# Cumulative decay rows: selector matmuls on TensorE, or a broadcast through device memory

**Profile.** The page is one execution under the profiler, slowest core; times in us unless marked ns, Lnnn a source line. Parts: engine busy times, 40 slices in busy tenths (PEclk is TensorE's granted clock), DMA queues, the critical chain, the costliest instruction groups (busy, mean ns, idle before and its releaser), DMA issues.

```text
span 3185.8 us, 49997 instructions; the slowest of 8 cores (3177.6 to 3185.8 us)
## 1 busy us (share of the span) xinstructions
PE 3030.3 (95%) x15832; PEld 1445.7 (45%) x16142; DVE 1651.5 (52%) x2605; ACT 1295.9 (41%) x2722; POOL 445.9 (14%) x836
## 2 busy tenths in 40 slices
PE   6999989999999989999999989999999999999997
PEld 2444445444444444444444444444444444444443
DVE  3877886666622356666321556665223566662114
ACT  4576655555411135555211245554111355551011
POOL 2111111111111101111111101111111111111111
PEclk9999999999999999999999999999999999999999
DMA  9988996878899988788999978778999888788996
GB/s 209 173 149 157 182 155 120 139 128 132 140 183 183 173 174 146 123 138 133 168 184 171 177 159 145 125 132 143 185 181 173 171 143 141 131 131 147 160 173 145
DMA packets 154191, 495.38 MB, mean 155 GB/s; under 512 B 17232, under 2 KB 17488, under 8 KB 153936
## 3 DMA queue, kind: packets, MB, share of 16 engines
q0 software_dynamic: 116496, 423.81, 79.1%
q1 hardware_dynamic: 37440, 68.35, 7.9%
HBM read 899.07 MB, written 16.78 MB: 287 GB/s over the span
## 4 chain that ended last, share of the span: by engine, by line
PE 62%; DVE 18%; issue 8%; ACT 7%; DMA 3%; SPq 1%; DVEq 1%; ACTq 0%
PE ps L628 51%; DVE sb_cacc L1154 6%; PE ps L647 4%; PE ps L631 3%; DMA sb_ybuf<-x_all 2%; DMA out<-sb_yac 1%; ACT sb_dec L962 1%; DVE sb_scT L1246 1%; DVE sb_xdec L1184 1%; ACT sb_dec L977 1%; ACT sb_cacc L877 1%; DVE sb_ybuf L1277 1%; DVE sb_yac L1260 1%; ACT L995 1%; DVE sb_hT L1035 1%
## 5 line engine op out<-in xcount | busy, mean ns | idle before, releaser
L628 PE MATMUL ps<-sb_hT,sb_ring 128*128 128x512 bf16 x7254 | 1683.4, 382 | 22.7 <-DVE sb_cbs L1228 7.7
L628 PEld LDWEIGHTS ps<-sb_hT,sb_ring 128*128 128x128 bf16 x7440 | 723.9, 98 | 869.4 <-issue 44.0
L542 POOL DMA_DIRECT2D sb_ring<-wn x808 | 429.3, 533 | 2683.6 <-PE ps L631 2322.4
L1154 DVE SCALAR_TENSOR_TENSOR sb_cacc<-sb_xpre,sb_cols,sb_cacc 128x512 f32<-128x512 f32 x672 | 503.0, 750 | 303.0 <-ACT sb_cacc L877 253.1
L628 PE MATMUL ps<-sb_ybuf,sb_ring 128*128 128x512 bf16 x1887 | 433.2, 379 | 2.4 <-DVE sb_ybuf L1277 0.7
L1131 DVE TENSOR_TENSOR sb_dec<-sb_dec,ps 128x512 f32<-128x512 f32 x128 | 88.1, 688 | 597.8 <-PE ps L631 597.8
L628 PE MATMUL ps<-sb_vm,sb_ring 128*128 128x512 bf16 x1638 | 380.9, 382 | 10.1 <-DVE sb_vm L1137 7.2
L894 ACT ACTIVATE sb_dec<-ps,sb_cols 128x512 f32<-128x512 f32 x128 | 88.0, 687 | 690.4 <-PE ps L631 690.3
L628 PEld LDWEIGHTS ps<-sb_ybuf,sb_ring 128*128 128x128 bf16 x1920 | 187.6, 98 | 228.1 <-issue 2.5
L628 PEld LDWEIGHTS ps<-sb_vm,sb_ring 128*128 128x128 bf16 x1680 | 163.8, 98 | 202.9 <-issue 15.3
L647 PE MATMUL ps<-sb_ring,sb_hT 128*128 128x512 bf16 x992 | 233.9, 386 | 12.9 <-DVE sb_cbs L1228 5.9
(11 more groups left out here) (204 smaller groups left out, 2510.8 us busy)
## 6 DMA issues: line engine op xcount, KB each, us to landing
sb_ring<-wn POOLq DMA_DIRECT2D x808, 512.0 KB, 8.3
sb_ybuf<-x_all SPq DMA_DIRECT2D x80, 256.0 KB, 16.0
sb_xt<-x_all SPq DMA_DIRECT2D x24, 256.0 KB, 8.6
out<-sb_e SPq DMA_DIRECT2D x24, 256.0 KB, 3.5
out<-sb_yac SPq DMA_DIRECT2D x24, 256.0 KB, 2.6
sb_gz<-x_all SPq DMA_DIRECT2D x16, 256.0 KB, 9.3
sb_cacc<-x_all SPq DMA_DIRECT2D x12, 256.0 KB, 5.8
sb_xpre<-x_all SPq DMA_DIRECT2D x9, 256.0 KB, 8.5
```

The source lines that it names most:

```text
L542: e.dma_start(out=ring[:, i % NSLOT, :], in_=wn[block_of(name, n)]).then_inc(*on("w%d" % (i % NSLOT), WEIGHTS[i], by=16))
L628: e.matmul(pb(b), lhsT=wv[:, kc, :], rhs=rhs[kc], start=(kc == 0), stop=False)
L1154: e.scalar_tensor_tensor(out=cacc[:, m % NCA, :], in0=xpre[:, m % NCV, t:t + 512], scalar=cols[:, C_CW + 32 * t + ci:C_CW + 32 * t + ci + ...
```

**Starting point.**

- time, median of 3 runs: 3189.47 us (3188.37 to 3648.56)
- the profiled execution: 3187.36 us, span 3185.8 us
- PE busy: 3030.3 us, 95%
- DVE busy: 1651.5 us, 52%
- ACT busy: 1295.9 us, 41%
- weight queue: 423.81 MB, 79.1% of the DMA engines' time
- sync queue: 68.35 MB, 7.9%

**Task.**

```python
a_cum = jnp.cumsum(adt, axis=2)              # per chunk of 128 positions, 32 heads in 8 groups of 4
seg = a_cum_t[..., :, None] - a_cum_t[..., None, :]
decay = jnp.where(causal, jnp.exp(seg), 0)
scores = cb[:, :, :, None] * decay           # cb = C.B within the chunk, per group
y_diag = einsum(scores, x)
y_off = einsum(cm, prev) * jnp.exp(a_cum)    # prev: the state that enters the chunk
# x, B and C come from a causal convolution over 4 positions of h @ w_in;
# then gated norm, two branch projections, sigmoid gates, an output projection, a residual and a norm
```

**Modification.** The cumulative decay, now float32 on 32 partitions, is stored to device memory once in each main pass (`as`). For each group one DMA (`br`) reads its four rows of 2 KB and writes them to all 128 partitions of `dec`, 1 MB. ScalarE takes exp(a_cum) from it in four half-partition pieces (`ee`) and then turns it in place into the differences (`re`). The selector matmuls, the tables that they use and the three-way split of `acT` on VectorE are gone. The C halo matmuls move into pass 4, ahead of the C projection and on its weights, with the last four columns of pass 3 kept in `hlast`. The first matmuls of the b0, b1 and o projections wait tile by tile. The beats of several units move.

```diff
-    return 24.0 * p if p < 4 else 99.0 + 176.0 * (p - 4)
+    return 24.0 * p if p < 4 else 97.0 + 176.0 * (p - 4)
...
-        if p == 3:
-            pl.put(t + 2.9, "ch", p, g)
...
+        if p == 4:
+            pl.put(t + 3.95, "ch", p, g)
+            pl.put(t + 4.95, "cx", p, g)
...
-        pl.put(t + 8.2, "cm", p, g)
+        pl.put(t + 9.0, "cm", p, g)
+        pl.put(t + 2.8 if g or p > 4 else t + 6.0, "br", p, g)
+        pl.put(t + 7.6, "ee", p, g)
         for hl in range(4):
-            pl.put(t + 9.2 + 0.5 * hl, "sg", p, g, hl)
-            pl.put(t + 9.5 + 0.5 * hl, "re", p, g, hl)
-        for j in range(2):
-            pl.put(t + 11.2 + 0.01 * j, "eb", p, g, j)
-        pl.put(t + 12.0, "ex", p, g)
+            pl.put(t + 8.3 + 0.7 * hl, "re", p, g, hl)
+        pl.put(t + 11.4, "ex", p, g)
...
+                elif u[0] == "as":
+                    e.wait_ge(*at("at0", p))
+                    e.dma_start(out=acd[p - 4], in_=acT[:]).then_inc(*on("as", p, by=16))
+                elif u[0] == "br":
+                    if g:
+                        e.wait_ge(*at("sm", p, g - 1))
+                    else:
+                        e.wait_ge(*at("as", p))
+                        ...
+                    e.dma_start(out=dec[:], in_=acd[p - 4][4 * g:4 * g + 4].unsqueeze(0).broadcast_to([128, 4, 512])).then_inc(
+                        *on("br", p, g, by=16))
...
-                    e.wait_ge(*at("xl11" if i else "xl6", 0))
+                    e.wait_ge(*at("xl15" if i else "xl6", 0))
...
-                        if i == 0:
-                            e.wait_ge(*(at("ga", p, 15) if n == "b0" else at("yo", p, 7, 1)))
...
-                        if i == 0:
-                            e.wait_ge(*at("mg", p, 15))
...
+                        rhs, ready = [mg[:, kc, :] for kc in range(16)], [("mg", p, kc) for kc in range(16)]
...
+                    for kc in range(16):
+                        if ready and i == 0:
+                            e.wait_ge(*at(*ready[kc]))
+                        m = e.matmul(pb(b), lhsT=wv[:, kc, :], rhs=rhs[kc], start=(kc == 0), stop=(kc == 15))
...
-                    e.matmul(pb(b), lhsT=pick[:, h:h + 1].broadcast_to([128, 128]), rhs=acT[:], start=True, stop=True).then_inc(
-                        *on("sg", p, g, hl))
...
-                    e.matmul(pb(b), lhsT=pick64[:, h:h + 2, :].rearrange("p h n -> p (h n)"), rhs=acT[:], start=True, stop=True).then_inc(
-                        *on("eb", p, g, j))
...
+                elif k == "ee":
+                    e.wait_ge(*at("br", p, g))
+                    for j in range(2):
+                        for r in range(2):
+                            m = e.activation(out=e2[64 * r:64 * r + 64, j, :], in_=dec[64 * r:64 * r + 64, 2 * j + r, :], func=AF.Exp)
+                    m.then_inc(*on("E2", p, g))
+                elif k == "re":
+                    ...
+                        m = e.activation(out=dec[:, hl, cs], in_=dec[:, hl, cs], func=AF.Relu,
+                                         bias=acum[:, c, 4 * g + hl:4 * g + hl + 1], scale=-1.0)
```

More of the change, by code:

```diff
@@ L106, in plan_prefix @@
     pl.put(b + 5.9, "de", p)
+    if p == 3:
+        pl.put(b + 2.0, "hk")
     plan_norm(pl, p + 1, b + 0.2, 0.75, b + 14.0, 0.55)
@@ L201, in plan_main @@
         pl.put(b + 1.0, "at", p)
+        pl.put(b + 1.1, "as", p)
     else:
@@ L212, in plan_main @@
         pl.put(b + 4.7, "at", p)
+        pl.put(b + 4.8, "as", p)
 def make_schedule():
@@ L246 @@
         WEIGHTS.append((_u[1], _u[2], _u[3]))
-    elif _u[0] == "ch":
-        WEIGHTS.append((_u[1], "C", _u[2]))
     elif _u[0] == "vv" and _u[3] == 0:
@@ L258, in weight_given_back @@
         return ("vv", p, i // 4, 3)
-    return ("ch", p, i) if name == "C" and not is_main(p) else ("pj", p, name, i)
+    return ("pj", p, name, i)
 def bank_given_back(u):
@@ L279, in bank_given_back @@
         return ({"nx": "rq", "nf": "fq", "da": "d5"}[k], a[0])
-    return ({"ch": "hoc", "vv": "bn", "mx": "mk", "k0": "rsw", "ac": "at1", "cb": "cm", "sg": "re", "eb": "E2",
+    return ({"ch": "hoc", "vv": "bn", "mx": "mk", "k0": "rsw", "ac": "at0", "cb": "cm",
              "yf": "yt", "yd": "yu", "yn": "ye"}[k],) + a
@@ L286, in released_by @@
     k, a = u[0], u[1:]
-    if k == "eb":
-        return ("ex",) + a[:2]
     if k == "st":
         return ("hc", a[0], a[1], 2 * a[2] + 1 if is_main(a[0]) else 0)
-    return ({"pj": "ev", "vv": "v1", "mx": "mk", "cb": "cm", "sg": "re", "yn": "ye", "ac": "at", "tr": "tv"}.get(k, k),) + a
-LATE = {"tr": 0.9, "st": 0.7, "sg": 0.3, "vv": 0.4, "mx": 0.4}
+    return ({"pj": "ev", "vv": "v1", "mx": "mk", "cb": "cm", "yn": "ye", "ac": "at", "tr": "tv", "ch": "cx"}.get(k, k),) + a
+LATE = {"tr": 0.9, "st": 0.7, "vv": 0.4, "mx": 0.4}
 def given_back_beat(u):
@@ L305, in bank_plan @@
         k = u[0]
-        if k in ("pj", "ch", "vv", "mx", "k0", "ac", "cb", "sg", "eb", "yn", "tr", "st"):
+        if k in ("pj", "ch", "vv", "mx", "k0", "ac", "cb", "yn", "tr", "st"):
             banks = [min((0, 1, 2, 3, 4, 7), key=lambda b: given_back_beat(held[b]) if b in held else -100.0)]
@@ L361, in _build @@
     wn = nc.dram_tensor("wn", [NBLK, 128, 2048], F32, kind="ExternalInput").ap()
+    acd = nc.dram_tensor("acd", [4, 32, 512], F32, kind="Internal").ap()
     wdt_d = nc.dram_tensor("wdt", [128, 512], F32, kind="ExternalInput").ap()
@@ L390, in _build @@
         mask = sb("mask", [128, 128], F32)
-        pick = sb("pick", [128, 32], BF16)
-        pick64 = sb("pick64", [128, 32, 64], BF16)
         WgT = sb("WgT", [128, 8, 128], BF16)
         Kc = sb("Kc", [128, 16, 128], F32)
+        hlast = sb("hlast", [128, 16, 4], BF16)
         wdt = sb("wdt", [128, 16, 32], BF16)
@@ L416, in _build @@
         yrs = sb("yrs", [128, 512], F32)
-        acT = sb("acT", [128, 512], BF16)
+        acT = sb("acT", [32, 512], F32)
         cbs = sb("cbs", [128, 512], F32)
@@ L420, in _build @@
         gmx = sb("gmx", [128, 512], F32)
-        acr = gmx
         xrs = sb("xrs", [128, 512], F32)
@@ L424, in _build @@
         adt = sb("adt", [128, 4, 32], F32)
-        adt_hi = sb("adt_hi", [128, 4, 4, 32], BF16)
-        adt_lo = sb("adt_lo", [128, 4, 4, 32], BF16)
+        adt_hi = sb("adt_hi", [128, 4, 32], BF16)
+        adt_lo = sb("adt_lo", [128, 4, 32], BF16)
         acum = sb("acum", [128, 4, 32], F32)
@@ L527, in sync @@
                         *on("xr%d" % (d % NRS), p, d, by=16))
+                elif u[0] == "as":
+                    _, p = u
+                    e.wait_ge(*at("at0", p))
+                    e.dma_start(out=acd[p - 4], in_=acT[:]).then_inc(*on("as", p, by=16))
+                elif u[0] == "br":
+                    _, p, g = u
+                    if g:
+                        e.wait_ge(*at("sm", p, g - 1))
+                    else:
+                        e.wait_ge(*at("as", p))
+                        if p > 4:
+                            e.wait_ge(*at("mg", p - 1, 15))
+                        else:
+                            e.wait_ge(*at("Kc", 15))
+                    e.dma_start(out=dec[:], in_=acd[p - 4][4 * g:4 * g + 4].unsqueeze(0).broadcast_to([128, 4, 512])).then_inc(
+                        *on("br", p, g, by=16))
                 elif u[0] == "fo":
@@ L613, in tensor @@
                     b = bank(u)
-                    if n in ("b0", "b1"):
-                        if i == 0:
-                            e.wait_ge(*(at("ga", p, 15) if n == "b0" else at("yo", p, 7, 1)))
-                        base = 16 if n == "b1" else 0
-                        rhs = [yT[:, base + kc, :] for kc in range(16)]
+                    ready = None
+                    if n == "b0":
+                        rhs, ready = [yT[:, kc, :] for kc in range(16)], [("ga", p, kc) for kc in range(16)]
+                    elif n == "b1":
+                        rhs = [yT[:, 16 + kc, :] for kc in range(16)]
+                        ready = [("yo", p, kc // 2, kc % 2) for kc in range(16)]
                     elif n == "o":
-                        if i == 0:
-                            e.wait_ge(*at("mg", p, 15))
-                        rhs = [mg[:, kc, :] for kc in range(16)]
+                        rhs, ready = [mg[:, kc, :] for kc in range(16)], [("mg", p, kc) for kc in range(16)]
                     else:
                         rhs = [hT(p)[:, kc, :] for kc in range(16)]
[L625 to L631, removed]
+                        if n == "x":
+                            ready = [("hT", p, kc) for kc in range(16)]
+                    for kc in range(16):
+                        if ready and i == 0:
+                            e.wait_ge(*at(*ready[kc]))
+                        m = e.matmul(pb(b), lhsT=wv[:, kc, :], rhs=rhs[kc], start=(kc == 0), stop=(kc == 15))
+                    m.then_inc(*on("pj", p, n, i))
                 elif k == "ch":
@@ L635, in tensor @@
                     b = bank(u)
```

(77 more changed lines are left out.)

**Effect.** Change in run time: -1.3%.

Compared run for run with the kernel before, the changed kernel takes 0.9867 of its time, 95% interval 0.9832 to 0.9901: 3189.47 x 0.9867 = 3147 us, 42 us less. The ratio rests on two of the five executions (median of all five 3198.65 us), 3137.20 and 3159.41 us: in the other three one die ran at a lower granted clock, and in the second of the two, the profiled one, cores 2 and 3 did (0.978 and 0.980). With no core under 0.986 the time was 3137.20 us, 52 us less than before.

The account below looks back on a forecast made before the run. The prediction took TensorE to bound the main passes: 3189 - 41 (selector matmuls) - 7 (merged tiles) - 20 (banks) + 3 (collisions and late first broadcast) = 3124 us, with a range from 3088 to 3162 us.

Parts of the forecast that it names:

- the matmul term: Groups of the main passes: taking 192 selector matmuls of 0.215 us each off TensorE saves 41 us in all.
- Six fewer bank users give back 20 of 32 us of waits: Groups of the main passes: with six fewer bank users each, about 20 of 32 us of TensorE's bank waits go.
- The wait on the merged tiles, 7.2 us: TensorE's wait on the merged tiles, 7.2 us in four, should vanish, since fifteen matmuls now cover the last tile.
- The C halo only moves, and its eight loads count for nothing: Halo matmuls only move to the next pass; eight loads disappear where TensorE was busy anyhow; nothing counted.
- 3 us for collisions: Broadcasts on the sync queue: 3 us taken back for collisions and the late first broadcast.
- the slow outcome that I feared: Broadcasts landing in 25 us or more: TensorE loses 4 us in each of 32 groups, 3252 us; over 2% slower 0.05.

**Why the forecast had the right sign and too large a size.**

The forecast was 3124 us, the time is 3147 us by the ratio, within its range: 42 us gained where 65 were forecast; where no core had a granted clock under 0.986 it is 3137 us, 52 us gained. The main cause of the gain is that TensorE lost work and bank users in the groups of the main passes (388.6 + 418.0 + 417.3 + 417.5 us before, 32 us less after) and that the list at the end of the prefix was put in a better order (pass 3, 119.5 to 102.0 us). The main cause of the shortfall is that half of the matmul time was no gain. The broadcasts, which set the cores apart, take 7 to 11 us of the time; the 10 us between 52 and 42 are clock and not the change. That the forecast came as near as it did is in part luck: 17 us in pass 3, which it had put at nothing, stand against 20 us that the matmul term had too many. Without them 3147 would be near 3164 us, outside the range.

1. **"192 selector matmuls at 0.215 us, 41 us": the step that was mis-sized.** It took TensorE's issue time for its time on the path, on the premise that TensorE is busy 49 to 50 us of most 50 us windows. That holds in the branch projections (214.9 of 216.8 us); the groups, where these matmuls stood, were busy 400 of 417 us. With 192 matmuls of the same size put back at the same beats, without taking a bank from the others, the groups grew by 21.4 us, not 41. In each of passes 5 to 7 the work at full clock rose by 10 us, as the 0.215 us say, but the waits shrank from 16.7 to 13.8 us and the estimated loss to the half clock from 7.1 to 5.1 us. Work that left this list left waits longer where the next thing comes from VectorE or ScalarE. The price of one was right: the Trainium skill ("TensorE: Matmul & The Clock Gate", section "Wait — 56ns, not 53.3ns?") gives 215.7 ns from start to start for 512 columns at 2.4 GHz, and the trace, two in 0.43 us, agrees.

2. **"Six fewer bank users give back 20 of 32 us of waits": about 14 us in passes 5 to 7, not all of it shown to be the banks.** Those stretches took 417.6 us before (mean of three) and 412.9 us with the matmuls in their old place but without their banks: 4.7 us each, of which 2.7 us are shorter waits and 1.4 us less half clock. The later place of the masking unit and the move of the selectors' ScalarE work fall in the same difference and were not taken apart. In pass 4 nothing of it is left: with the matmuls in place its groups took 392.0 us against 388.6 us before, and two new costs fall there: the halo products, 3.6 us where they stood before, and the broadcasts, without most of whose bytes the changed kernel's groups of pass 4 took 378.8 us instead of 384.7.

3. **"The wait on the merged tiles, 7.2 us": held.** The branch projections with the first output projection's start behind them went from 216.8 to 214.5 us and by as much in each of the four passes, 9.2 us, and the wait is gone from TensorE's list.

4. **"The C halo only moves, and its eight loads count for nothing": the loads did, the pass did not.** What I did not read in the diff is the start of the main passes, beat 97 for 99. Before, the last state products of pass 3 stood alone on TensorE's list, waited 9.3 us for VectorE and left the engine at a granted clock of 0.50 (1.2 GHz) around it. With the start beat alone put back, pass 3 went from 102.0 to 115.5 us; with the halo alone put back, to 105.6 us. So 13.5 us are the order and 3.6 us the halo's own products, which pass 4 now has to do; with the halo back in pass 3 the groups of pass 4 did not get shorter by them (388.0 against 384.7 us, medians of cores that spread over 9 us and more).

5. **"3 us for collisions": too little, and it is paid in the slowest core.** The broadcasts land in 10.1 us, well within the five beats allowed (near 20 us), so the slow outcome that I feared, ScalarE held in every group, did not come: it waited for a broadcast in one or two groups of 32, 4.7 to 9.2 us in all on cores 0, 4 and 6. But 1 MB at a time delays weights in the first main pass: its groups took 381 to 396 us, depending on the core, and the four cores over 385 us are the four on which TensorE waited 8 to 15 us in all for the weight ring. With the broadcast cut to an eighth of its bytes the groups took 379 us on all eight, and the whole time was 3126 to 3130 us instead of 3137, 7 to 11 us less. The ratios, 0.9867 and 0.9821, lie 15 us apart, with intervals that overlap; that the bytes do it rests on the stretches.

The terms together: 21 + 14 + 17 + 9 us, less 3 us in pass 4, make the 58 us of a typical core. The time of 3137 us shows 52 of them; the spread of the cores takes the other 6 or so.

A theory of mine that fell: TensorE waits up to 7 us in the first group of a main pass, and ScalarE there stood 10.2 us for the outputs of the pass before, because the exponential now comes earlier. With that exponential 2.6 beats later ScalarE stood no more, the three stretches moved by less than 2 us, and the whole time by 1 us. VectorE then waits for the same output stores (8.0 and 4.5 us) in its own list, ahead of the work that TensorE needs. The Trainium skill ("TensorE: Matmul & The Clock Gate", section "Architectural detail: the array is 16× 32×32, not 1× 128×128") calls the queues of these two engines strictly first in, first out; the trace agrees: ScalarE had copied v by 1154.6 us, and VectorE's statistics of it began at 1161.5 us, only after the last of the output products that stood before them (from 1160.2 us).

Open: why the collisions fall on the first main pass and hardly on passes 5 to 7, where the same 1 MB is sent, was not tried.

**What to carry to other kernels.**

On a TensorE that is 95% busy, matmuls can be worth less than their issue time: in this list, with 17 us of waits in every 410 us, half of what was taken out came back as wait and as half clock. Read a diff for every number that moves the order: a start two beats earlier was worth 13.5 us, 192 matmuls 21. And when work is moved onto DMA, look at every core: the stretches of a typical core gained 58 us and the time 52, because transfers of 1 MB hit the cores unequally.

**What the runs showed of the hardware.**

A wait of 9.3 us on TensorE cost more than itself: the granted clock was 0.50 around it, and the next fifteen matmuls of 512 columns took 5.08 us instead of 3.40 us. On two cores of one die, 2 and 3, the granted clock was 0.81 for about 160 us while cores 0 and 1 had 0.99, and groups that take 407 us took 428. A broadcast of 8 KB of device memory to 128 partitions, 1 MB in all, landed in 10.1 us as a median, between weight loads of 512 KB that took 8.8 us; 128 KB of it to 16 partitions landed in 6.3 us, so over half of the time was not for the bytes. On core 4, the 1 MB and then the 128 KB:

```profile
DMA to landing us min/median/max: 6.5/10.6/12.8
...
DMA to landing us min/median/max: 4.3/6.3/7.6
```
